# Another place for the last half slab of w_o, and later waits at the start of attention, w_o and down

### What is the reference?

```python
h = rms_norm(x, n_mix_pre) * (1 + sc1) + sh1
q, k, v, u, vb, ga, gb = split(h @ w_in)              # w_in 2048 x 9216
o_a = softmax(q k^T * scale (+ bias)) v                # context; or neighbourhood + cached keys
vn  = layer_norm(gelu(vb), ln_v)                       # the gMLP
o_b = gelu(u) * (w_s @ vn + b_s)                       # per chunk of 128 positions
m = sigmoid(ga) * (o_a @ w_pa) + sigmoid(gb) * (o_b @ w_pb)
y = m @ w_o                                            # 2048 x 2048
x = x + g1 * rms_norm(y, n_mix_post)
h = rms_norm(x, n_ffn_pre) * (1 + sc2) + sh2
y = (silu(h @ w_gate) * (h @ w_up)) @ w_down           # 2048 x 5632, 5632 x 2048
x = x + g2 * rms_norm(y, n_ffn_post)
```

### What was edited?

The last half of w_o goes to the 8 KB from 8 KB on, over LNG and BS, and its load waits for their last reader in place of w_pb's last matmul. `("wd", 3, 0)` has that place after it. TensorE's three waits ahead of attention's first scores move to its first weighted sum, and ScalarE runs one Exp on a single column after the eighth V tile of the second half. w_o waits for m's first token half at t = 0 and for the second at t = 4. down waits for the product of slab 16 at first and for the last ahead of its fourth part; its eight sums take the PSUM banks in the order in which the FFN leaves them.

```diff
-            elif key[0] == "wpb" or key == ("wo", 4):
+            elif key[0] == "wpb":
                 put(key, 196, "wpb", "wpb")
+            elif key == ("wo", 4):
+                put(key, 8, "c8", "c8")
...
             if key == ("wd", 3, 0):
-                put(key, 8, "wd8")
+                put(key, 8, "c8", "c8")
...
+        zero, early = stat_cols(1), stat_cols(1)
...
+                if key == ("wo", 4):
+
+                    pool.wait_ge("dve", "ob", 7, 1)
...
-            pe.wait_ge("act", "v", 1, 9)
-            pe.wait_ge("vc", "in")
-            pe.wait_ge("pool", "ones")
-
             def scores(n):
...
                 pe.wait_ge("act", "exp", n)
+                if n == 0:
+                    pe.wait_ge("act", "v", 1, 9)
+                    pe.wait_ge("vc", "in")
+                    pe.wait_ge("pool", "ones")
...
             wo = []
-            pe.wait_ge("dve", "m", 3, 3, 1)
             for t in range(8):
+                if t % 4 == 0:
+                    pe.wait_ge("dve", "m", 3, 3, t // 4)
                 for cb in range(4):
...
-            pe.wait_ge("dve", "up", 21, 1, 1)
+            pe.wait_ge("dve", "up", 16, 1, 1)
+            after = BK[("up", 21, 1, 1)] + 1
+            for t in range(8):
+                BK[("down", t)] = (after + t) % 8

             def down(cb, kk, t, w):
-                ps = bank(t, "dve", "z", cb, t) if kk == 0 else banks[t]
+                if (cb, kk) == (0, 3):
+                    pe.wait_ge("dve", "up", 21, 1, 1)
+                bk = BK[("down", t)]
+                ps = bank(bk, "dve", "z", cb, t) if kk == 0 else banks[bk]
...
+                        if (cs, t) == (1, 7):
+                            A.activation(out=early, in_=zero, func=AF.Exp)
```

More of the change, by code:

```diff
@@ L1120, in act_program @@
                     act.wait_ge("act", "y2sq", *DOWN_TILES[n_ - 2])
-                A.activation(out=junk2[n_ % 2], in_=banks[t][:, :], func=AF.Square, accum_out=ss2[:, t, cb:cb + 1]).then_inc(
+                A.activation(out=junk2[n_ % 2], in_=banks[BK[("down", t)]][:, :], func=AF.Square, accum_out=ss2[:, t, cb:cb + 1]).then_inc(
                     *tick("act", "y2sq", cb, t))
@@ L1466, in dve_program @@
                         dve.wait_ge(f"res{t - 2}", "out")
-                V.tensor_tensor(out=dst, in0=banks[t][:, :], in1=gn2[i], op=ALU.mult).then_inc(*tick("dve", "z", cb, t))
+                V.tensor_tensor(out=dst, in0=banks[BK[("down", t)]][:, :], in1=gn2[i], op=ALU.mult).then_inc(*tick("dve", "z", cb, t))
                 if cb < 3:
```

### What did one profiled run look like?

How to read it: one execution, slowest core, us unless ns; L and a number is a source line. 1 busy time by engine, 2 the same in 40 slices (tenths; PEclk the granted TensorE clock), 3 DMA queues, 4 the chain that set the end, 5 groups by cost and what they waited for, 6 DMA issues and landing times.

```text
span 1928.7 us, 22601 instructions; the slowest of 8 cores (1923.0 to 1928.7 us)
## 1 busy us (share of the span) xinstructions
PE 1815.6 (94%) x9236; PEld 867.5 (45%) x9236; DVE 411.2 (21%) x776; ACT 329.8 (17%) x667; POOL 121.7 (6%) x149
## 2 busy tenths in 40 slices
PE   2559999999999999997999999999999999999998
PEld 2324554654444444443554444444444444444443
DVE  2313210434152121223551111111111110001024
ACT  4101211753111111002451000000000000001010
POOL 1000000100000000000010000000000000000000
PEclk9669999999999999998999999999999999999999
DMA  9999797869898766985759877867677655656757
GB/s 237 173 171 190 127 167 131 142 101 143 136 160 132 128 109 110 149 160 119 204 122 120 81 64 80 82 76 74 75 83 77 64 69 83 91 76 105 109 116 261
DMA packets 157941, 236.21 MB, mean 122 GB/s; under 512 B 7888, under 2 KB 120592, under 8 KB 153232
## 3 DMA queue, kind: packets, MB, share of 16 engines
q0 software_dynamic: 146080, 181.15, 68.0%
q1 hardware_dynamic: 10608, 45.22, 7.5%
q10 hardware_dynamic: 1152, 8.39, 1.1%
HBM read 394.89 MB, written 21.00 MB: 216 GB/s over the span
## 4 chain that ended last, share of the span: by engine, by line
PE 87%; DMA 11%; issue 1%; DVE 0%; ACT 0%; SPq 0%; POOL 0%; DVEq 0%; ACTq 0%; POOLq 0%
PE bank L620 61%; PE bank L932 15%; DMA big<-w_ada 5%; PE bank L621 4%; DMA big<-w_in 3%; DMA big<-w_o 1%; PE bank L787 1%; DMA big<-xin 1%; PE bank L673 1%; PE bank L887 1%; DMA big<-w_down 1%; PE bank L598 1%; PE bank L766 0%; PE bank L768 0%; PE bank L613 0%
## 5 line engine op out<-in xcount | busy, mean ns | idle before, releaser
L620 PE MATMUL bank<-big 128*128 128x512 bf16 x5818 | 1313.5, 377 | 12.4 <-DMA big<-w_o 8.8
L620 PEld LDWEIGHTS bank<-big 128*128 128x128 bf16 x5818 | 567.8, 98 | 686.6 <-issue 23.3
L932 PE MATMUL bank<-big 128*128 128x512 bf16 x1408 | 304.2, 379 | 2.4 <-DVE big L1455 1.3
L932 PEld LDWEIGHTS bank<-big 128*128 128x128 bf16 x1408 | 137.6, 98 | 168.9 <-issue 3.3
L1455 DVE TENSOR_TENSOR big<-bank,big 128x512 bf16<-128x512 f32 x88 | 60.9, 692 | 535.5 <-PE bank L621 534.6
L621 PE MATMUL bank<-big 128*128 128x512 bf16 (+1 forms) x422 | 159.1, 377 | 0.0
L1114 ACT ACTIVATE big<-bank 128x512 f32<-128x512 f32 x88 | 52.5, 597 | 542.0 <-PE bank L621 542.0
L1069 ACT ACTIVATE big<-bank 128x512 bf16<-128x512 f32 x64 | 38.2, 597 | 288.6 <-PE bank L621 288.6
L1467 DVE TENSOR_TENSOR big<-bank,big 128x512 f32<-128x512 f32 x32 | 22.1, 691 | 239.7 <-ACT big L1121 230.8
L527 POOL DMA_DIRECT2D big<-w_gate x22 | 25.1, 1142 | 613.5 <-PE bank L621 572.6
L621 PEld LDWEIGHTS bank<-big 128*128 128x128 bf16 x422 | 41.3, 98 | 48.9
(11 more groups left out here) (144 smaller groups left out, 784.9 us busy)
## 6 DMA issues: line engine op xcount, KB each, us to landing
big<-w_ada POOLq DMA_DIRECT2D x24, 2048.0 KB, 18.0
big<-w_in POOLq DMA_DIRECT2D x18, 2048.0 KB, 33.9
big<-w_gate POOLq DMA_DIRECT2D x22, 1024.0 KB, 17.3
big<-w_up POOLq DMA_DIRECT2D x22, 1024.0 KB, 21.5
big<-w_down POOLq DMA_DIRECT2D x14, 1408.0 KB, 13.4
big<-xin SPq DMA_DIRECT2D x18, 1024.0 KB, 11.2
x1s<-big ACTq DMA_DIRECT2D x8, 1024.0 KB, 5.3
big<-x1s SPq DMA_DIRECT2D x8, 1024.0 KB, 12.1
```

The lines of the kernel that those rows point to most:

```text
L620: T.matmul(ps, lhsT=lhs(k), rhs=rhs(k), start=(k == 0), stop=False)
L932: mm = T.matmul(ps[:, :], lhsT=actT[t // 4][:, k0 + k, (t % 4) * 128:(t % 4 + 1) * 128], rhs=w[:, k, :], start=(kk == 0 and k == 0), stop= ...
```

### How fast was the old version?

| | |
|---|---|
| median of 3 runs | 1930.45 us (1929.34 to 1930.81) |
| profiled execution | 1929.71 us |
| its span, slowest of 8 cores | 1928.7 us (1923.0 to 1928.7) |
| PE (TensorE) busy | 1815.6 us, 94% |
| DVE, ACT, POOL busy | 411.2, 329.8, 121.7 us |
| chain that ended last | PE 87%, DMA 11%, issue 1% |
| granted clock, mean of the span | 0.975 |

### Did it help?

The kernel needs nearly the same time, 0.22% less.

| | before | after |
|---|---|---|
| median | 1929.9 us | 1926.12 us |
| ratio, 95% interval | | 0.9978 (0.9971 to 0.9986) |
| profiled execution, its span | 1928.7 us (core 7) | 1925.2 us (core 3) |
| spans of the 8 cores, mean | 1925.9 us | 1921.8 us |
| PE busy | 1815.6 us | 1814.2 us |

The change makes the kernel faster by 0.22% by the ratio (0.14 to 0.29%), which is 4.2 us; the medians of the table are 3.8 us (0.20%) apart.

What follows compares the result with a forecast made beforehand. The prediction took the kernel to be bound by TensorE, which waits only in a few places. Its terms, 2.05 + 1.4 + 0.1 = 3.55 us off, took 1930.45 to 1926.9 us, range 1921.5 to 1929.5 us.

Steps and rivals of the forecast that it cites:

- Attention: At attention's start, scores allowed at once and the exponential's table loaded earlier take 2.05 us off, lasting to the end.
- down: At down's start, TensorE's 1.26 us wait for VectorE's last product goes, with its restart: about 1.4 us off.
- The new place: Issuing w_o's last piece near 856, not 868.33, gains little (landing near 888); if wrong, up to 8.79 + 2.14 us more.
- w_o's start: At w_o's start, TensorE's 1.58 us wait shrinks by about 0.85 us, of which 0.1 us is counted as gain.
- The way to slower: w_o's last piece delays those ahead; TensorE waits some 6 us at the third piece: about 1933 us, slower 0.03.

### Why was the prediction right, and which terms were off?

The forecast was 1926.9 us with 1921.5 to 1929.5 as its range; the time is 1926.12 us. The ratio is 0.22% below before, with 0.14 to 0.29% as its interval, so whether the gain is over 0.2%, on which the forecast was split evenly, stays undecided. The forecast had 3.55 us off; the mean span of the 8 cores fell by 4.1 us. The main cause of the measured gain is the start of attention, which lost 2.3 us in the mean of the 8 cores; the start of down gave 1.4 us and w_o about 0.5. The new place of w_o's last half gave nothing.

- **Attention, forecast at 2.05 us off.** Right in mechanism. From the last V matmul to the first weighted sum it takes 1.54 us in place of 3.53, as the first scores no longer wait and ScalarE's table (1.28 us) is loaded while it idles. With this part alone undone the kernel was 1.5 us slower by ratios (with intervals that overlap), and 2.5 us slower by medians (1931.9 us, with the mean attention 1.9 us longer) than the variant with only the old place back (1929.41 us), on the same chip. The 1.99 us of idle time went on every core; the rest of the 2.3 us came from what the forecast, which took one core for all, did not have. On some cores (2 of 8 before, 3 of 8 with the part undone) the granted clock fell to 0.50, TensorE's 1.2 GHz, after the old idle times, which made attention 1.4 to 1.8 us longer, and that is gone on all 32 cores profiled with the new start. Against that, on 14 of those 32 attention now waits 0.2 to 1.6 us for its first bias slab. On the chip of the variants these two nearly cancelled; in the comparison of before and after the clock gave more than the bias slab took (a wait of 0.2 and 0.4 us on two of the 8 cores).
- **down, forecast at 1.4 us off.** Right: the gap of 1.24 us turned into the usual overlap of 0.17 us, 1.41 us in all. With this part alone undone the gap was back (1.23 to 1.26 us on all cores) and the kernel 1.2 us slower by ratios, whose intervals overlap; the gap itself is the firmer figure.
- **The new place, forecast at nothing.** Right, and the point on which the forecast could have missed by 10 us: if the last piece of w_o, issued earlier, had landed earlier too, TensorE's wait for it and the slow matmuls behind it would have gone. (Their price was put at 8.79 + 2.14 us with 3.24 us for 15 matmuls at full clock; the row shows 3.40 us, which makes the second term 1.98.) The piece was issued 13 us earlier and TensorE waited 9.21 us for w_o as against 8.79. With the old place alone put back the load was issued at 867.96 in place of about 855.4, the wait was 8.44 us in the mean of the cores against 8.47 with the new place, and the ratio to before 0.9973 against 0.9978. The load that ends last is set by the bytes that the DMA engines have to move from 856 us on, with a share near 1 until 887. That this is the limit was shown by moving the bytes: with the same piece loaded ahead of the third slab, in the engines' pause between 847 and 856 us, the wait fell to 1.6 to 3.6 us and the kernel took 0.9947 of before (0.9932 to 0.9961), where the changed kernel takes 0.9978. The token rows come from SyncE's queue and w_o from GpSimd's, and still share this time: from 856 to 887 us of the changed kernel's core 3 the packets of w_o (4.19 MB) took 81.8% of the 16 engines' time and those of SyncE's queue (2.07 MB) 19.0%. The Trainium skill ("DMA: Bandwidth & Descriptors", Issuing engines are not separate DMA queues) says that transfers started by different engines run on the same 16 DMA engines and interleave; the trace agrees, as these two shares fill the same 16 engines, with a total of 0.93 to 1.08 in each stretch from 856 to 887 us.
- **w_o's start, forecast at 0.85 us earlier and 0.1 us of use.** The start came 0.91 us earlier, and the wait at the fourth group grew by 0.43 us in the mean. So some 0.5 us was kept where 0.1 was forecast. The variants with the old place back and with attention's start undone, which also have this start and this order of loads, took 18.96 and 18.97 us in the mean from w_o's first group to its fourth, the variant with down's start undone 19.63, the changed kernel 18.99 and the kernel before 18.56. So kernels with the same code differ there by 0.7 us, and the cores of one kernel by 2 us; it stays open whether that 0.5 us is more than the spread of the landing. No variant undid w_o's later wait by itself.
- **The way to slower, a delay of the pieces ahead in the same burst,** did not come: TensorE waited for w_o once, at the fourth group, in the changed kernel as before.

### What carries over to other kernels?

Before a load is issued earlier, look at what the DMA engines do between the old and the new time of issue: if they are full, as here, only loading fewer bytes behind that point, or moving some into an earlier pause, brings the landing forward. An unused place in SBUF is worth as much as the pause in the DMA that it lets a load fill, so the order of the loads has to change with it. Waits of one or two microseconds at a change of stage are worth removing one by one (wait only for what is read first, load the table of the next function while its engine idles), as their gain lasts when everything behind is ordered by the busiest engine. Here attention kept 1.9 to 2.3 us of its part, though on some cores the earlier start met a bias slab that had not landed yet.

### What was not expected of the hardware?

Two idle times of TensorE, 1.0 and 1.7 us with 0.8 us of work between them, were followed by a fall of the granted clock to 0.50 for 3 to 4 us on 5 of 16 cores, which run the same program, and by none on the other 11. On the slowest core of the kernel before, attention took 61.21 us, and 59.54 on its quickest core, where the clock stayed at 1.00. With one idle time of 0.9 us in their place the clock stayed at 1.00 there on all 32 cores profiled. Which of the two idle times matters was not tried, and why only some cores show it stays open.
